# The sample rows of an input projection as one fp32 unit on two halves of the array, and another order of the first requests

## The chip, the cores and the metric

The kernel runs on the 8 cores of one Trainium2 chip, the same program on each with its own share of the rows. Each core has TensorE (PE), VectorE (DVE), ScalarE (ACT), GpSimd (POOL) and SyncE (SP), 16 DMA engines, an SBUF and a PSUM of 8 banks. The metric is the device time of the slowest core, in microseconds.

## The reference

One step of a hybrid encoder layer for two groups that share weights: 1024 prompt rows and 64 sample rows, model width 2048, all in fp32.

```python
mod = silu(c) @ w_ada + b_ada                  # per group: shift, scale, gate
h = x * (1 + scale) + shift
qa, ka, va, ga, qb, kb, vb, gb, qi, ki, wi = split(h @ w_in)
oa = sliding_window_attention(qa, ka, va)      # with sinks and a relative bias
score = sum_over_heads(relu(qi @ ki.T) * wi)   # indexer
ob = attention over the top-k keys by score    # 256 for prompt rows, 144 for sample rows
y = concat(oa * silu(ga), ob * silu(gb)) @ w_out
x = layer_norm(ALPHA * x + gate * y)
```

Returned are the rows x of both groups and their keys and values ka, va, kb, vb, ki.

## The kernel before

Each core owns 128 prompt rows and 8 of the 64 sample rows, as queries. Keys and values of group b and the index keys (kb, vb, ki: 320 columns, `KVB`) it makes for all 1024 prompt rows and the 64 sample rows; ka and va (256 columns, `KVA`) only for its own tile of 128 prompt rows, the tile ahead of it, and the sample rows; qi and wi (4 x 130 columns, `QW`) only for its own rows.

**Blocks.** The width of 2048 is walked in 8 blocks p of two row tiles of 128 (`NP`, `PK`). A block brings four adaLN chunks of 1 MB, one chunk `first` of w_in columns (2 x 1096 columns) and one x block (2 x 1096 columns: 896 columns of other prompt rows, 64 sample rows from `X_SMP` = 896, 8 own sample rows, 128 own prompt rows). All weights pass through a ring of six buffers. SP issues in the order of `CHUNKS`: four adaLN chunks, then `first`, then x; each request waits until the chunk six places ahead has been used (`load_chunk`, L407 to L417), an x block until the splits and copies of the block two ahead are done (`load_x`, L419 to L424). Ahead of all of it SP issues c_t and the three inputs of the bias lines (L400 to L402).

**Within a block.** TensorE makes the adaLN rows of block p + 1 (`mod_step`, L1005) between the units of block p and turns them into columns (`mod_turn`, L1013); VectorE copies them (`mod_rows`, L709, `mod_columns`, L718). ScalarE then modulates x in place, in the order 896 prompt columns, 72 sample columns, 128 own columns, for each of the two row tiles (`modulate`, L478), and rounds w_in into `w_hi` (`hi_of`, L469); POOL (VectorE in block 0) makes the rest `w_lo` (`lo_of`, L389). VectorE splits x into a rounded part and a rest (`split_h`, L728 and L730); POOL copies the own rows to `h_rows` (`keep_rows`, L649).

**Units.** TensorE then runs 15 units a block into four PSUM banks in turn. First `own_sample_unit` (L1049, "quarter unit" below): qi and wi of the 8 own sample rows, plain fp32, from `h_rows`, on four column groups of the array. Then 14 `kv_unit`s (L1032 to L1034) in the order of `UNITS`: KVB columns of 8 prompt tiles and then of the sample rows (unit 8), two of qi and wi of the own rows, KVA columns of three tiles, the sample rows last (unit 13). A kv unit is three matmuls of rounded fp32 (hi*hi, hi*lo, lo*hi) for each of two row tiles; on sample rows it has 64 columns of the array. VectorE adds each unit's bank to the sum kept in SBUF (`keep`, L740 in block 0, L743 after) and counts `kv_read`; a unit waits for the keep four units ahead of it. VectorE's program is one list: after keep 7 comes the split of the next x block's first row tile, after keep 10 that of the second (`SPLIT_UNITS`; 11 and 13 in block 6); the adaLN copies come after keeps 2 and 3 (8 and 9 in block 6).

**After block 6** TensorE makes the first 14 of 16 steps of two projection tiles (`project`, L1126; 136 moving columns, plain fp32), then block 7, and between its units four side steps that turn keys and indexer queries (`AFTER_UNIT`): `ki` 0 after unit 8, `ki` 4 after 10, `qi` after 12, `small` (sample keys and queries) after 13. ScalarE copies each out of PSUM (L506 to L515) and reads the tiles (L539, L540). From tile 2 on the indexer's logits (L1101) are woven into the projections, VectorE sums the scores and takes the top-k (L903, L905), and attention, the gate and the output projection (L1160) follow.

## Time and profile before

| | |
|---|---|
| median of 2 runs | 486.35 us (485.93 to 486.76) |
| the profiled execution | 485.64 us |
| its span, core 7 of 8 (479.3 to 483.9 us) | 483.9 us |
| PE busy | 434.4 us (90%) |
| PE weight loads busy | 361.7 us (75%) |
| DVE busy | 286.5 us (59%) |
| ACT busy | 142.0 us (29%) |
| POOL busy | 101.4 us (21%) |
| HBM read | 126.48 MB |
| chain that ended last | PE 63%, DMA 20%, DVE 9% of the span |

Times in rows are microseconds from the start of the span; an instruction's line is that of the kernel before. Busy shares are means over stages with different limits, so a stage is read from its own stretch. A matmul's row gives its time in the pipe, and matmuls overlap: the time that one takes from the next is the difference of two starts. A plain fp32 matmul stands as two records.

### The profile page before, as it was taken

To read this page: it belongs to the slowest core of one execution; us is meant where nothing else is said; L and a number is where in the kernel's file an instruction comes from. 1 tells how busy PE (TensorE), PEld (TensorE's weight loads), DVE (VectorE), ACT (ScalarE), POOL (GpSimd) and SP (SyncE) were. 2 spreads that over 40 slices of the span, in tenths; PEclk is the share of its full clock that TensorE was granted. 3 is DMA by queue.
4 is the path that set the end of the run, shared out by engine and by line. 5 is a ranking of instruction groups with operands and counts; after the bars stand their busy time and mean duration, and the time that the engine had idled before them with its cause. 6 is when DMAs were issued, how large, how long until landed. Compare 5 with 4: busy or idle time off the path is not lost.

```text
span 483.9 us, 10071 instructions; the slowest of 8 cores (479.3 to 483.9 us)
## 1 busy us (share of the span) xinstructions
PE 434.4 (90%) x4241; PEld 361.7 (75%) x4241; DVE 286.5 (59%) x563; ACT 142.0 (29%) x278; POOL 101.4 (21%) x95
## 2 busy tenths in 40 slices
PE   5539697897977999999999999999999999999990
PEld 1228586786967789759999999998555547999990
DVE  4153645646366454589999998889775632122226
ACT  1042240412404120443212523110756444100115
POOL 0012340513415130040011122100132221001811
PEclk9999899998999999999999999999999999999996
DMA  7999999999999995385799999977799977099503
GB/s 186 317 330 323 338 328 326 334 329 333 334 330 340 329 320 194 122 270 184 272 281 300 304 280 290 246 241 253 213 277 287 336 251 284 1 312 334 226 0 92
DMA packets 25180, 128.78 MB, mean 266 GB/s; under 512 B 2992, under 2 KB 10112, under 8 KB 10672
## 3 DMA queue, kind: packets, MB, share of 16 engines
q1 hardware_dynamic: 19088, 121.87, 75.1%
q10 hardware_dynamic: 6048, 6.28, 6.7%
q8 instruction: 33, 0.54, 0.4%
q14 instruction: 11, 0.09, 0.1%
HBM read 126.48 MB, written 1.66 MB: 265 GB/s over the span
## 4 chain that ended last, share of the span: by engine, by line
PE 63%; DMA 20%; DVE 9%; issue 3%; ACT 3%; SPq 1%; POOL 1%; DVEq 0%
PE psum L1126 20%; DMA rows_plain<-in_x_t 20%; PE psum L1160 12%; PE psum L1230 4%; PE psum L1005 4%; PE psum L1032 4%; PE psum L1168 3%; PE psum L1256 3%; PE psum L1033 3%; PE psum L1034 3%; DVE rows_plain L905 2%; DVE kept L903 2%; PE psum L1203 2%; PE psum L1101 2%; ACT rows_plain L478 2%
## 5 line engine op out<-in xcount | busy, mean ns | idle before, releaser
L1126 PEld LDWEIGHTS psum<-kept 128*128 128x128 f32 x1024 | 120.6, 190 | 8.7 <-issue 7.7
L1126 PE MATMUL psum<-kept 128*128 128x136 f32 x1024 | 125.0, 281 | 0.0
L1032 PE MATMUL psum<-weights_rounded,rows_rounded 128*128 128x320 f32 (+3 forms) x224 | 74.2, 331 | 20.0 <-DVE kept L743 12.9
L743 DVE TENSOR_TENSOR kept<-kept,psum 128x320 f32<-128x320 f32 (+3 forms) x98 | 43.5, 460 | 49.9 <-PE psum L1034 49.8
L1033 PE MATMUL psum<-weights_rounded,rows_rounded 128*128 128x320 f32 (+3 forms) x224 | 69.0, 308 | 0.0
L1034 PE MATMUL psum<-weights_rounded,rows_rounded 128*128 128x320 f32 (+3 forms) x224 | 68.9, 308 | 0.0
L1032 PEld LDWEIGHTS psum<-weights_rounded,rows_rounded 128*128 128x128 f32 (+1 forms) x224 | 41.9, 187 | 29.7 <-DVE kept L743 11.5
L1160 PE MATMUL psum<-scoring_plain,kept 128*128 128x136 f32 x512 | 60.5, 279 | 0.0
L1160 PEld LDWEIGHTS psum<-scoring_plain,kept 128*128 128x128 f32 x512 | 59.7, 190 | 0.3 <-issue 0.3
L675 POOL TENSOR_SCALAR weights_plain<-weights_plain,kept 128x256 f32<-128x256 f32 (+3 forms) x34 | 26.5, 787 | 148.3 <-DVE kept L871 78.8
L389 POOL TENSOR_TENSOR weights_rounded<-kept,weights_rounded 128x1096 fp32r<-128x1096 f32 x14 | 35.7, 2571 | 94.6 <-ACT weights_rounded L469 94.6
L903 DVE MAX8 kept<-rows_plain 128x8 f32<-128x1024 f32 (+1 forms) x50 | 52.9, 1057 | 1.2
L905 DVE MATCH_REPLACE8 rows_plain<-kept,rows_plain 128x1024 f32<-128x1024 f32 (+1 forms) x50 | 52.1, 1041 | 0.0
L469 ACT ACTIVATE weights_rounded<-kept 128x1096 fp32r<-128x1096 f32 x16 | 17.0, 1111 | 90.3 <-DMA kept<-in_w_first 90.3
L1005 PE MATMUL psum<-kept 128*2 128x128 f32 x1024 | 38.2, 294 | 4.9 <-DMA kept<-in_w_ada_first 3.9
L1033 PEld LDWEIGHTS psum<-weights_rounded,rows_rounded 128*128 128x128 f32 (+1 forms) x224 | 42.2, 188 | 0.2
L1034 PEld LDWEIGHTS psum<-weights_rounded,rows_rounded 128*128 128x128 f32 (+1 forms) x224 | 42.1, 188 | 0.2
L478 ACT ACTIVATE rows_plain<-rows_plain,kept 128x896 f32<-128x896 f32 (+2 forms) x48 | 28.9, 680 | 39.6 <-DMA rows_plain<-in_x_t 32.5
L1005 PEld LDWEIGHTS psum<-kept 128*2 128x2 f32 x1024 | 24.8, 89 | 15.5 <-issue 6.9
L564 ACT ACTIVATE weights_plain<-psum 128x512 f32<-128x512 f32 x42 | 23.3, 595 | 41.3 <-PE psum L1230 37.7
L553 ACT ACTIVATE weights_plain<-weights_plain,kept 128x257 f32<-128x257 f32 (+3 forms) x34 | 27.4, 812 | 14.0 <-DVE kept L845 9.7
L943 DVE SCALAR_TENSOR_TENSOR rows_plain<-psum,kept,scoring_plain 128x8 f32<-128x8 f32 (+1 forms) x32 | 7.7, 284 | 36.3 <-PE psum L1160 36.3
(176 smaller groups left out, 426.5 us busy)
## 6 DMA issues: line engine op xcount, KB each, us to landing
kept<-in_w_tiles SPq DMA_DIRECT2D x48, 1024.0 KB, 9.5
kept<-in_w_ada_first SPq DMA_DIRECT2D x32, 1024.0 KB, 17.3
kept<-in_w_ada_gate SPq DMA_DIRECT2D x16, 1024.0 KB, 7.2
rows_plain<-in_x_t SPq DMA_DIRECT2D x8, 1096.0 KB, 25.0
kept<-in_w_first SPq DMA_DIRECT2D x8, 1096.0 KB, 21.4
weights_plain<-bias_lines ACTq DMA_DIRECT2D x16, 256.0 KB, 8.0
scoring_plain<-in_x_rows ACTq DMA_DIRECT2D x1, 1088.0 KB, 10.6
kept<-in_consts SPq DMA_DIRECT2D x1, 992.5 KB, 9.9
```

The source lines that it names most:

```text
L389: engine.tensor_tensor(w_lo[v % SS], raw, w_hi[v % SS].bitcast(F32), ALU.subtract).then_inc(lo_ready, 1)
L478: ins = act.activation(x[:, i, a:b], x[:, i, a:b], ACT.Identity, bias=m[:, i, w:w + 1], scale=m[:, PK + i, w:w + 1])
L553: ins = act.activation(v, v, ACT.Exp, scale=-1.0, bias=stat[:, i, w:w + 1], accum_out=stat[:, i, 2 + w:3 + w])
L743: dve.tensor_tensor(dst, dst, src, ALU.add).then_inc(kv_read, 1)
L903: dve.max(top, sc).then_inc(step, 1)
L905: dve.match_replace(sc, top, sc, TAKEN).then_inc(step, 1)
L1005: ins = pe.matmul(bank(6 + p % 2)[32 * j:32 * j + 2, 0:P], c_t[:, 2 * k:2 * k + 2], w[:, P * j:P * j + P], start=(k == 0), stop=(k == KT - ...
L1032: pe.matmul(Z, hi, w_hi[f][:, c:c + n], start=(i == 0), stop=False)
L1033: pe.matmul(Z, hi, w_lo[f][:, c:c + n], start=False, stop=False)
L1034: ins = pe.matmul(Z, lo, w_hi[f][:, c:c + n], start=False, stop=(i == PK - 1))
L1126: ins = pe.matmul(tile_psum(t)[:, 0:ROWS], w[:, P * k:P * k + P], h_rows[:, k, :], start=(k == 0), stop=(k == KT - 1))
L1160: ins = pe.matmul(out_psum(t)[:, 0:ROWS], w[:, P * k:P * k + P], mixed[:, k, :], start=(k == 0), stop=(k == KT - 1))
```

## The change

The 64 sample rows leave `UNITS`, so a block has 12 kv units (0 to 7 KVB of the prompt tiles, 8 and 9 qi and wi, 10 and 11 KVA of two tiles). A new `sample_unit` follows the quarter unit ahead of them: 576 columns KVB + KVA of the raw chunk as two halves of 288 (`HALF_S`), the first on PSUM rows 0 to 63 and the second on rows 64 to 127, plain fp32, from the modulated x itself. Its sum lies on 128 rows; in block 7 VectorE copies the part on rows 64 to 127 to its places on rows 0 to 63 (`smp_moved`). The quarter unit too reads the modulated x, not `h_rows`. ScalarE modulates the sample columns first and counts them (`hs_ready`), and both leading units wait for that count instead of POOL's `h_kept`. Splits, adaLN copies and side steps get new places in the shorter list; `small` and `qi` change places, `wis` is copied with `qi`. SP's reuse of a `first` buffer and of an x buffer waits for the new unit. The four small first requests go from SP's to ScalarE's queue, ahead of ident and b_col; TensorE waits for the Silu of c behind the bias lines' matmuls instead of ahead of them.

```diff
 XC = X_ROWS + ROWS
-X_AT = [P * s for s in range(OWN)] + [X_ROWS + OWN_S, X_SMP]
-UNITS = [(s, 0, KVB) for s in range(SLOTS + 1)] + [(OWN, KVB + KVA + i * 2 * QW, 2 * QW) for i in range(2)] \
-    + [(s, KVB, KVA) for s in (PREV, OWN, SMP)]
+X_AT = [P * s for s in range(OWN)] + [X_ROWS + OWN_S]
+HALF_S = (KVB + KVA) // 2
+UNITS = [(s, 0, KVB) for s in range(SLOTS)] + [(OWN, KVB + KVA + i * 2 * QW, 2 * QW) for i in range(2)] \
+    + [(s, KVB, KVA) for s in (PREV, OWN)]
 NU = len(UNITS)
-BLOCK_UNITS = NU + 1
+BLOCK_UNITS = NU + 2
 KV_BANKS = 4
-ROW_UNIT, TURN_UNIT = [2] * 6 + [8], [3] * 6 + [9]
-SPLIT_UNITS = [(7, 10)] * 6 + [(11, 13)]
+ROW_UNIT, TURN_UNIT = [2] * 6 + [7], [3] * 6 + [8]
+SPLIT_UNITS = [(7, 9)] * 6 + [(10, 11)]
...
-    return BLOCK_UNITS * p + 1 + u
+    return BLOCK_UNITS * p + 2 + u
...
-AFTER_UNIT = {8: ("ki", 0), 10: ("ki", 4), 12: ("qi",), 13: ("small",)}
+AFTER_UNIT = {6: ("ki", 0), 8: ("ki", 4), 10: ("small",), 11: ("qi",)}
...
 SIDE_AT = {u: n for n, u in enumerate(SIDE_LIST)}
-SIDE_BANKS = {("ki", 0): (6,), ("ki", 4): (7,), ("qi",): (6,), ("small",): (7,), ("ssum",): (0, 1), ("ka",): (2,), ("own_v",): (3,),
+SIDE_BANKS = {("ki", 0): (6,), ("ki", 4): (7,), ("small",): (6,), ("qi",): (7,), ("ssum",): (0, 1), ("ka",): (2,), ("own_v",): (3,),
...
     modrow_ready, mod_turned, b_ready, mod_ready = (count(n) for n in ("modrow_ready", "mod_turned", "b_ready", "mod_ready"))
-    h_ready, h_hi, h_split, h_kept = (count(n) for n in ("h_ready", "h_hi", "h_split", "h_kept"))
+    hs_ready, h_ready, h_hi, h_split, h_kept = (count(n) for n in ("hs_ready", "h_ready", "h_hi", "h_split", "h_kept"))
...
     wi_ready = count("wi_ready")
-    kv_stored = count("kv_stored")
+    kv_stored, smp_moved = count("kv_stored"), count("smp_moved")
...
     def _(sp):
-        sp.dma_start(c_t, io["c_t"]).then_inc(c_loaded, 16)
-        for dst, name in ((relb, "rel_bias"), (onehot, "onehot"), (onehot_s, "onehot_s")):
-            sp.dma_start(dst, io[name]).then_inc(line_loaded, 16)
...
                     sp.wait_ge(lo_ready, PK * (m + 1))
-                    sp.wait_ge(kv_done, BLOCK_UNITS * m + 1)
+                    sp.wait_ge(kv_done, BLOCK_UNITS * m + 2)
...
                 sp.wait_ge(h_kept, PK * (p - 1))
+                sp.wait_ge(kv_done, BLOCK_UNITS * (p - 2) + 2)
...
+        act.dma_start(c_t, io["c_t"]).then_inc(c_loaded, 16)
+        for dst, name in ((relb, "rel_bias"), (onehot, "onehot"), (onehot_s, "onehot_s")):
+            act.dma_start(dst, io[name]).then_inc(line_loaded, 16)
...
             for i in range(PK):
-                for w, a, b in ((0, 0, X_SMP), (1, X_SMP, X_ROWS + OWN_S), (0, X_ROWS + OWN_S, XC)):
+                for w, a, b in ((1, X_SMP, X_ROWS + OWN_S), (0, 0, X_SMP), (0, X_ROWS + OWN_S, XC)):
                     ins = act.activation(x[:, i, a:b], x[:, i, a:b], ACT.Identity, bias=m[:, i, w:w + 1], scale=m[:, PK + i, w:w + 1])
+                    if a == X_SMP:
+                        ins.then_inc(hs_ready, 1)
...
             elif u[0] == "qi":
+                act.activation(cols(wis, 2), cols(qiw, QW)[:, :, P:QW], ACT.Copy, scale=IDX_HEADS ** -0.5)
...
                 act.activation(ktb_s[:, PAST:], B[:, SAMPLE:2 * SAMPLE], ACT.Copy)
-                act.activation(cols(wis, 2), cols(qiw, QW)[:, :, P:QW], ACT.Copy, scale=IDX_HEADS ** -0.5)
...
             act.wait_ge(kv_read, NP * BLOCK_UNITS)
+            act.wait_ge(smp_moved, 1)
...
             s, c, n = UNITS[u]
-            v = unit_at(p, u)
-            rows = SAMPLE if s == SMP else P
-            dst = kvb[0:rows, s, 0:n] if c == 0 else kva[0:rows, s - PREV, :] if c == KVB else qiw[:, c - KVB - KVA:c - KVB - KVA + n]
-            src = bank(v % KV_BANKS)[0:rows, 0:n]
+            dst = kvb[:, s, 0:n] if c == 0 else kva[:, s - PREV, :] if c == KVB else qiw[:, c - KVB - KVA:c - KVB - KVA + n]
+            keep_in(p, unit_at(p, u), dst, n)
+        def keep_in(p, v, dst, n):
+            src = bank(v % KV_BANKS)[:, 0:n]
...
         for p in range(NP):
-            v = BLOCK_UNITS * p
-            dve.wait_ge(kv_done, v + 1)
-            if p == 0:
-                dve.tensor_copy(qiw_s, bank(v % KV_BANKS)[:, 0:QW]).then_inc(kv_read, 1)
-            else:
-                dve.wait_ge(kv_read, v + 1 - BLOCK_UNITS)
-                dve.tensor_tensor(qiw_s, qiw_s, bank(v % KV_BANKS)[:, 0:QW], ALU.add).then_inc(kv_read, 1)
+            keep_in(p, BLOCK_UNITS * p, qiw_s, QW)
+            keep_in(p, BLOCK_UNITS * p + 1, kvb[:, SMP, 0:HALF_S], HALF_S)
+            if p == NP - 1:
+                dve.wait_ge(kv_read, BLOCK_UNITS * p + 2)
+                dve.tensor_copy(kvb[0:SAMPLE, SMP, HALF_S:KVB], kvb[SAMPLE:P, SMP, 0:KVB - HALF_S])
+                dve.tensor_copy(kva[0:SAMPLE, 2, :], kvb[SAMPLE:P, SMP, KVB - HALF_S:HALF_S]).then_inc(smp_moved, 1)
...
                     high_keys(AFTER_UNIT[u - 1])
-        high_keys(("small",))
...
         pe.wait_ge(psum_zeroed, 1)
-        pe.wait_ge(c_silu, 1)
...
                 pe.wait_ge(lo_ready, PK * (p + 1))
-                if p == 0:
-                    pe.wait_ge(lines_ready, 1)
...
                 pe.wait_ge(kv_read, v + 1 - KV_BANKS)
-            rows = SAMPLE if s == SMP else P
-            Z = bank(v % KV_BANKS)[0:rows, 0:n]
+            Z = bank(v % KV_BANKS)[:, 0:n]
...
                 a = X_AT[s]
-                hi, lo = xh[p % 2][:, i, a:a + rows], xl[p % 2][:, i, a:a + rows]
+                hi, lo = xh[p % 2][:, i, a:a + P], xl[p % 2][:, i, a:a + P]
...
             v = BLOCK_UNITS * p
-            pe.wait_ge(h_kept, PK * (p + 1))
+            pe.wait_ge(hs_ready, PK * (p + 1))
...
                     c = W1 * i + KVB + KVA + QW * j
-                    ins = pe.matmul(bank(v % KV_BANKS)[32 * j:32 * j + OWN_S, 0:QW], h_rows[:, PK * p + i, 0:OWN_S], w[:, c:c + QW],
+                    ins = pe.matmul(bank(v % KV_BANKS)[32 * j:32 * j + OWN_S, 0:QW], xs[p % 2][:, i, X_ROWS:X_ROWS + OWN_S], w[:, c:c + QW],
                                     start=(i == 0), stop=(i == PK - 1), tile_position=(0, 32 * j))
+            ins.then_inc(kv_done, 1)
+        def sample_unit(p):
+            w = ring[CHUNK_AT["first", p] % RING]
+            v = BLOCK_UNITS * p + 1
+            if p:
+                pe.wait_ge(kv_read, v + 1 - KV_BANKS)
+            for i in range(PK):
+                for h in range(2):
+                    c = W1 * i + HALF_S * h
+                    ins = pe.matmul(bank(v % KV_BANKS)[SAMPLE * h:SAMPLE * h + SAMPLE, 0:HALF_S], xs[p % 2][:, i, X_SMP:X_ROWS], w[:, c:c + HALF_S],
+                                    start=(i == 0), stop=(i == PK - 1), tile_position=(0, SAMPLE * h))
...
             if n == 0:
-                pe.wait_ge(more_loaded, 16 * MORE)
...
             elif u == ("ki", 4):
+                pe.wait_ge(more_loaded, 16 * MORE)
                 pe.wait_ge(kv_read, unit_at(NP - 1, OWN) + 1)
+            elif u == ("small",):
+                pe.wait_ge(smp_moved, 1)
             elif u == ("qi",):
-                pe.wait_ge(kv_read, unit_at(NP - 1, 10) + 1)
+                pe.wait_ge(kv_read, unit_at(NP - 1, 9) + 1)
...
         lines()
+        pe.wait_ge(c_silu, 1)
...
             own_sample_unit(p)
+            sample_unit(p)
...
+        pe.wait_ge(h_kept, EARLY_K)
...
         own_sample_unit(NP - 1)
+        sample_unit(NP - 1)
...
+        pe.wait_ge(h_kept, KT)
```

## Rows read from the trace of the kernel before

**Rows 1.** Stage table, core 7: stretch, engines' busy time, granted clock, DMA share, GB/s

```profile
140.00:150.00 10.00, 10.00 (x162) 8.87 (x151) 3.44 (x9) 2.13 (x2) 1.82 (x1) 1.00 0.96 324
155.00:160.00 5.00, 4.09 (x32) 3.46 (x32) 4.75 (x10) 0.00 (x0) 0.62 (x1) 0.66 0.97 336
159.00:177.00 18.00, 18.00 (x226) 13.86 (x219) 6.71 (x17) 3.87 (x5) 5.04 (x2) 1.00 0.96 318
190.00:195.00 5.00, 5.00 (x40) 4.90 (x40) 2.92 (x6) 0.59 (x1) 0.00 (x0) 1.00 0.06 23
```

**Rows 2.** Timeline of ScalarE, core 7: start, us, line, what [idle before, releaser]

```profile
150.57 3.61 ACT L478 ACTIVATE rows_plain<-rows_plain,kept 128x896 f32<-128x896 f32 x6 [1.53 <-DMA rows_plain<-in_x_t]
166.03 2.13 ACT L469 ACTIVATE weights_rounded<-kept 128x1096 fp32r<-128x1096 f32 x2 [11.85 <-DMA kept<-in_w_first]
175.25 3.61 ACT L478 ACTIVATE rows_plain<-rows_plain,kept 128x896 f32<-128x896 f32 x6 [7.09 <-DVE kept L718]
```

**Rows 3.** Spans and granted clock of the fastest and the slowest core

```profile
core 0: 479.3 us, clock 0.984
...
core 7: 483.9 us, clock 0.982
```

**Rows 4.** Timeline of ScalarE, core 0

```profile
146.07 3.61 ACT L478 ACTIVATE rows_plain<-rows_plain,kept 128x896 f32<-128x896 f32 x6 [1.39 <-DMA rows_plain<-in_x_t]
...
170.47 3.61 ACT L478 ACTIVATE rows_plain<-rows_plain,kept 128x896 f32<-128x896 f32 x6 [5.35 <-DVE kept L718]
```

**Rows 5.** Timeline of SP's requests at the start, core 7

```profile
0.74 0.39 SPq L400 DMA_DIRECT2D kept<-in_c_t  x1
...
2.57 2.23 SPq L417 DMA_DIRECT2D kept<-in_w_ada_first  x4
```

**Rows 6.** Stage table, core 7, at the start

```profile
2.00:3.00 1.00, 0.00 (x0) 0.00 (x0) 0.52 (x2) 0.99 (x2) 0.00 (x0) 1.00 0.70 108
3.00:4.00 1.00, 0.00 (x0) 0.00 (x0) 1.00 (x1) 0.20 (x1) 0.00 (x0) 1.00 0.63 41
```

**Rows 7.** Chain that ended last, core 7, in order of time: start, us, what

```profile
245.06 11.32 PE psum L1126 x96
...
359.20 1.90 PE psum L1256 x32
```

**Rows 8.** Timeline of TensorE at the opening of block 6, core 7

```profile
155.91 0.58 PE L1032 MATMUL psum<-weights_rounded,rows_rounded 128*128 128x256 f32 x1 [2.54 <-DVE kept L743]
...
158.43 0.41 PE L1034 MATMUL psum<-weights_rounded,rows_rounded 128*64 128x256 f32 x1
158.77 0.75 PE L1049 MATMUL psum<-kept 128*8 128x130 f32 x16
159.45 0.41 PE L1032 MATMUL psum<-weights_rounded,rows_rounded 128*128 128x320 f32 x1
```

**Rows 9.** Timeline of TensorE around the sample units of blocks 6 and 7

```profile
173.30 0.40 PE L1005 MATMUL psum<-kept 128*2 128x128 f32 x8
...
176.71 0.28 PE L1032 MATMUL psum<-weights_rounded,rows_rounded 128*64 128x256 f32 x1
...
177.41 6.65 PE L1126 MATMUL psum<-kept 128*128 128x136 f32 x56
...
191.76 0.31 PE L1032 MATMUL psum<-weights_rounded,rows_rounded 128*64 128x320 f32 x1
...
192.63 0.60 PE L1076 MATMUL psum<-kept 128*64 128x128 f32 x4
```

**Rows 10.** Timeline of VectorE around the split of block 6, core 7

```profile
155.38 1.14 DVE L743 TENSOR_TENSOR kept<-kept,psum 64x320 f32<-64x320 f32 x3
...
157.20 1.30 DVE L730 TENSOR_TENSOR rows_rounded<-rows_plain,rows_rounded 128x1096 fp32r<-128x1096 f32 x1
```

**Rows 11.** Timeline of ScalarE ahead of the first logit, core 7

```profile
197.03 0.60 ACT L510 ACTIVATE scoring_plain<-psum 128x512 f32<-128x512 f32 x1 [1.28 <-PE psum L1082]
...
198.83 0.27 ACT L540 ACTIVATE rows_plain<-psum 128x128 f32<-128x128 f32 x1
```

## The prediction

> **What bounds the kernel now.** I read the spans of the cores first, then the stage table, then the timelines of the engines around the places where the stages meet. The kernel has two parts. Up to about 150 us it walks the eight input blocks while the transfers run without a gap: the DMA share is 0.96 of the core's sixteen engines at 140 to 150 us [rows 1]. From then on TensorE has the work and the transfers wait for ring buffers: by 190 to 195 us the DMA share is 0.06, and TensorE is busy for the whole of those 5 us [rows 1]. The seam is the landing of the last-but-one x block (block 6), which ScalarE starts to modulate at 150.57 us on the slowest core [rows 2]. Block 7's modulation, at 175.25, no longer waits for a transfer but for VectorE's line 718, that is, for adaLN columns that TensorE makes between the units of block 6 [rows 2].
>
> How stiff is all that follows? Core 7 modulates block 7 at 175.25 and ends at 483.9, so 308.65 us later [rows 2, 3]; core 0 does so at 170.47 and ends at 479.3, 308.83 later [rows 3, 4]. What a core gains ahead of that place it keeps to the end, and what it loses too. So I cost the change up to about 199 us, where the first logits are multiplied, and carry the sum through unchanged.
>
> **The start.** SP issues four small loads first, at 0.74 us and on, and the first adaLN chunk at 2.57 [rows 5]. The change gives the small ones to ScalarE's queue, so the chunk can be issued at about 0.74: 1.83 us earlier. The bytes are the same, and as the transfers set the time of x block 6, all blocks shift with them. But the small loads aren't free: between 2 and 4 us the DMA share is 0.70 and 0.63 at only 108 and 41 GB/s [rows 6], so their packets hold the engines for about 0.70 + 0.63 = 1.3 us, time that the chunk would now share with them. Bounds: 1.83 (nothing lost) and 1.83 - 1.3 = 0.5 (all of it lost). I take 1.2, the middle. The Trainium skill, "Trainium Kernel Development and Optimization", Key Constraints, says that requests from several issuing engines run on the same 16 DMA engines, so that a second issuer saves issue time only; by that rule the gain is the 1.83 at most and the sum below 4.1 in place of 3.5, and no trace here shows the two queues mixed at the start. The constants for the bias lines may land later than now, and TensorE's first work with them; I cost that at nothing, since what sets block 6 is the transfer queue, which stays full through the blocks [rows 1]; without that cover it would cost what it is late, about the 1.3 us above. ScalarE's four requests put off its Silu by the same 1.83, which the bias lines, now ahead of the wait for it, cover.
>
> **The opening of block 6.** Sample rows were two of 14 units of each block, three rounded passes on half an array. They go, and one plain fp32 unit goes ahead of the block: 2 row tiles x 2 halves = 4 matmuls of 288 columns. Its price: fp32 matmuls of 136 columns come at 11.32 us for 96 records, two records each, so 0.236 us [rows 7]; 288 columns make 0.236 x 288/136 = 0.50. Are two halves run side by side? The 16 matmuls on 64 columns of the array at line 1256 take 1.90 us, 0.24 for two [rows 7]; by the rate above one of 128 columns alone takes 0.22. So two pairs take 1.0 us, by the dearer rate 0.24 x 288/128 = 0.54 a pair 1.1, and I take 1.1. If the halves ran one after the other it would be 2.1. The skill's page "TensorEngine Tiling (Array Packing)", Key Properties, says that a change of tiling mode drains TensorE; by that rule the added step from quarters to halves costs something once a block, which no row here shows alone; it would be added to the 1.1.
>
> Where does it land? In block 5's last units TensorE waits, since VectorE is in the split of block 6: units resume at 155.91, and the last of twelve matmuls starts at 158.43, so 0.21 to 0.23 us each, against 0.70/6 = 0.12 for the same form later [rows 8, 9]; the granted clock of 155 to 160 us is 0.66, part of it the lower of the two levels, 1.2 and 2.4 GHz [rows 1]. Block 6's quarter unit follows at 158.77, its first kv unit at 159.45 [rows 8].
> After the change four units of block 5 stand behind the split's start instead of six, and TensorE has four banks for them; so it comes to the small leading units without that wait, and waits there. They need only the sample columns, which ScalarE now modulates first, and a free bank: VectorE's first keep behind the split, 155.38 + 1.14/3 = 155.8 [rows 10]. At the low level the quarter unit takes about 1.1 and the new unit about 2.0 us: 158.9. VectorE, with two keeps instead of three ahead of the second split (1.14 x 2/3), has the split done about 0.38 earlier than 158.5 and one keep later frees the bank, 158.5 [rows 10]. TensorE is the later one: block 6's first kv unit at 159.0, a gain of 0.45. With a high clock VectorE would set 158.6, a gain of 0.85; with halves in turn at the low clock 2.0 more is paid, a loss of 1.5.
>
> SP's queue: the request that reuses the w chunk's buffer waits for the new unit too. The quarter unit frees it after 158.77 now [rows 8], the new unit at 158.9 + 0.1 then; behind it stand the tiles' chunks, and the transfers still have w and x of block 7 to bring, w until 166.03 [rows 2]. Nothing, then; if that queue were empty, the 0.1 to 1 us by which block 6 opens later in the worse cases.
>
> **Block 6 itself.** From 159.45 to 177.41 TensorE runs without a wait: it is busy for all 18.00 us between 159 and 177, at a clock of 1.00 [rows 1]. The change takes both sample units out: 177.41 - 176.71 = 0.70 for the one and 192.63 - 191.76 = 0.87 for the other, read in block 7 where nothing is mixed in [rows 9]. 1.57 us, in full: the adaLN chunks that it meets earlier have landed, since block 7's w chunk, queued behind them, is there by 166.03, when ScalarE rounds it [rows 2], and TensorE's last adaLN step starts at 173.30 now [rows 9] and, on the same front, 1.3 earlier then. A switch less between kv units and adaLN steps may add 0.2.
>
> **Block 7.** Ahead of it TensorE makes the early parts of two tiles (177.41 to 184) [rows 9], which cover the modulation and the splits; with the front 2 us earlier on both sides that cover stays. Then the quarter unit, the new unit (1.1) and 12 units in place of 14: 1.57 - 1.1 = 0.45 gained; between -0.55 (halves in turn) and 0.6. VectorE's two added copies (64 rows to the other half; an estimate: no more than two keeps) hide behind that: VectorE needs about 0.4 a unit [rows 10] and TensorE 0.87.
> The side steps change order: "qi", not "small", now stands last. Before the first logit TensorE waits for ScalarE's read of tile 0, 198.83 + 0.27 = 199.10, which follows the "small" copies [rows 11]. Now it follows the copies of wis and of 128x512 qi, 0.60 us [rows 11]: I estimate 0.2 later, between 0 and 0.3. Behind that wait stand tile 2 and all logits, so it counts in full.
>
> **The sum.** 1.2 + 0.45 + 1.6 + 0.45 - 0.2 = 3.5 us. The profiled execution took 485.64 (its span 483.9 and 1.7 around it), so 482.1; it lies 0.7 below the median of the runs, 486.35, which would give 482.85. I say 482.4, between the two, and give the rivals on that footing.
>
> **Rivals.**
> (1) The start gives nothing, because the chunk and the small loads share the engines or the first descriptors are slow anyhow (the rate of 41 GB/s is far from full): 2.3 gained, 483.7. For it speaks the busy share of [rows 6]; against it, that the four requests ahead of the chunk are gone from its queue in any case [rows 5].
> (2) The two halves of the new unit run in turn. Then block 6 opens 1.5 late and block 7 loses 0.55: 1.2 - 1.5 + 1.6 - 0.55 - 0.2 = 0.55 gained, 485.4. Against it, line 1256 [rows 7].
> (3) TensorE doesn't drop to the low level ahead of block 6, as the leading units fill its wait: 0.4 more by VectorE's bound; 482.0. Against it, that VectorE holds the first bank until 155.8 either way.
> (4) The other side: the half-width fp32 unit leaves TensorE at the low level on into block 6. A kv unit then takes 0.87 x 0.21/0.12 = 1.5 us, 0.65 more, and the two adaLN steps between units slow down too; at 0.7 a unit the 3.5 are eaten at the fifth unit, and through all twelve it would be 8.4 - 3.5 = 4.9 us slower: 490.9. Against it: after a wait as long, with the quarter unit in the same place, the clock is 1.00 from 159 us on [rows 1].
> That the kernel's end doesn't follow its front at all (VectorE's top-k being the bound by itself) is spoken against by the cores: 308.65 against 308.83 [rows 2, 3, 4].
>
> **How the numbers follow.** The forecast 0.60, its own range 481.3 to 483.6; rival 1 0.14, rival 2 0.09, rival 3 0.10, rival 4 0.05, something unnamed 0.02. The range of 8 in 10 takes in rival 3 with the best of the other bounds (1.83 at the start, 0.2 of switches, 0.6 in block 7, nothing at the logits: 5.1 gained, 480.9) and reaches towards rival 2: 480.8 to 485.2. Two per cent, which is about what a measurement of this kernel can tell from no change, is 9.7 us; the sum is about a third of that and rival 4 about half of it, so only something unnamed goes past it, or a low level that lasts beyond block 6. So faster 0.02, same 0.95, slower 0.03.
>
> **What would show it.** The first adaLN chunk issued at about 0.8 us and x block 6 modulated about 1.2 earlier (149.4 on a like core); the new unit's 8 records in about 1.1 us at full clock; block 6's first kv unit to the early tiles in 16.3 us in place of 17.96; block 7's modulation near 172.5; from there to the end about 307.7, which is 308.65 less 0.70 (block 6's second sample unit) and what block 7 and the logits bring. Wrong would be: x block 6 at the same time as before, the new unit at 2 us, an idle stretch of TensorE ahead of block 7's leading units, or a low granted clock in 160 to 175 us.

## The result, and the profile after

The changed kernel takes 481.23 us (median) where the kernel before takes 484.97 on the same chip: a ratio of 0.9913, 95% interval 0.9892 to 0.9935. Three more comparisons on other chips gave 0.9944 (0.9917 to 0.9971), 0.9936 (0.9913 to 0.9959) and 0.9919 (0.9889 to 0.9949). Times each chip's own time of before, these are 4.2, 2.8, 3.1 and 3.9 us, 3.5 in the mean. That is less than 2%, and each interval still leaves no change well outside. Some executions of any kernel here run at a lower granted clock and several per cent longer (537.29 us, one of these eleven), and the ratios leave them out.

The profiled execution took 480.6 us. From its page, after: the span, busy times, and the chain that ended last.

```profile
span 478.8 us, 10001 instructions; the slowest of 8 cores (475.5 to 478.8 us)
...
PE 430.1 (90%) x4209; PEld 354.0 (74%) x4209; DVE 287.0 (60%) x557; ACT 141.9 (30%) x278; POOL 100.9 (21%) x95
...
PE 69%; DMA 12%; DVE 11%; issue 3%; ACT 2%; POOL 1%; ACTq 0%; DVEq 0%; SPq 0%
```

PE's busy time falls by 4.3 us, its weight loads by 7.7. That isn't the gain itself: only what lies where TensorE is the bound counts. The chain has PE at 69% and DMA at 12% where it had 63% and 20%: on core 2 it leads back through two of the x transfers, on core 7 before through four. Core 2's x block 6 comes 5 us earlier than core 7's did [rows 2]. The slowest core is core 2 now, not the one whose x block 6 lands last (core 6). Core 2's start in SP's timeline, then the three marks in ScalarE's timeline that answer to [rows 2]:

```profile
0.74 2.03 SPq L414 DMA_DIRECT2D kept<-in_w_ada_first  x4
```

```profile
145.38 3.61 ACT L479 ACTIVATE rows_plain<-rows_plain,kept 128x72 f32<-128x72 f32 x6 [0.36 <-DMA rows_plain<-in_x_t]
161.37 2.13 ACT L470 ACTIVATE weights_rounded<-kept 128x1096 fp32r<-128x1096 f32 x2 [12.38 <-DMA kept<-in_w_first]
170.66 3.61 ACT L479 ACTIVATE rows_plain<-rows_plain,kept 128x72 f32<-128x72 f32 x6 [7.17 <-DVE kept L722]
```

The first adaLN chunk is asked for at 0.74 us where it was 2.57 [rows 5]. From block 7's modulation to the end core 2 takes 478.8 - 170.66 = 308.14 us; core 7 took 308.65 before.

The opening of block 6 in TensorE's timeline, after, core 2 (it answers to [rows 8]):

```profile
151.69 1.05 PE L1050 MATMUL psum<-kept,rows_plain 128*8 128x130 f32 x16 [3.14 <-DVE kept L749]
152.67 2.19 PE L1063 MATMUL psum<-kept,rows_plain 128*64 128x288 f32 x8
154.79 0.64 PE L1033 MATMUL psum<-weights_rounded,rows_rounded 128*128 128x320 f32 x1
155.22 0.47 PE L1034 MATMUL psum<-weights_rounded,rows_rounded 128*128 128x320 f32 x1
...
157.65 0.42 PE L1033 MATMUL psum<-weights_rounded,rows_rounded 128*128 128x320 f32 x1
157.91 0.31 PE L1034 MATMUL psum<-weights_rounded,rows_rounded 128*128 128x320 f32 x1
```

And on core 0 of the same execution:

```profile
151.60 0.63 PE L1050 MATMUL psum<-kept,rows_plain 128*8 128x130 f32 x16 [0.82 <-DVE kept L749]
152.16 1.19 PE L1063 MATMUL psum<-kept,rows_plain 128*64 128x288 f32 x8
154.24 0.39 PE L1033 MATMUL psum<-weights_rounded,rows_rounded 128*128 128x320 f32 x1 [0.89 <-DVE kept L749]
```

Two different openings. Core 2 waits 3.14 us for a bank and comes out of it at the low level: the new unit takes 154.79 - 152.67 = 2.1 us, the first kv unit still runs at about 0.27 a matmul, and 0.15 comes only in the second. Core 0 waits 0.82 in one piece, runs the new unit at full clock, and then waits 0.89 more for VectorE's keep. The stage tables, core 2 and then core 0, say the same in the granted clock (the column ahead of the DMA share):

```profile
150.00:155.00 5.00, 3.31 (x25) 1.46 (x26) 4.77 (x9) 0.00 (x0) 1.37 (x2) 0.58 0.97 325
155.00:160.00 5.00, 5.00 (x49) 3.68 (x50) 1.34 (x3) 0.00 (x0) 0.00 (x0) 0.74 1.00 336
160.00:172.00 12.00, 12.00 (x154) 9.46 (x153) 4.55 (x11) 3.46 (x4) 5.04 (x2) 1.00 0.99 332
```

```profile
150.00:155.00 5.00, 3.29 (x36) 2.22 (x35) 4.95 (x9) 0.22 (x1) 1.00 (x1) 1.00 0.99 341
```

Block 7 and the first logit on core 2, TensorE's timeline, after:

```profile
178.69 0.63 PE L1050 MATMUL psum<-kept,rows_plain 128*8 128x130 f32 x16
179.25 1.19 PE L1063 MATMUL psum<-kept,rows_plain 128*64 128x288 f32 x8
180.38 0.41 PE L1033 MATMUL psum<-weights_rounded,rows_rounded 128*128 128x320 f32 x1
...
192.35 1.09 PE L1142 MATMUL psum<-kept 128*128 128x136 f32 x8
193.53 1.13 PE L1117 MATMUL psum<-scoring_plain 64*128 64x512 f32 x4
```

The new unit takes 180.38 - 179.25 = 1.13 us at full clock, no idle stretch ahead of it.

**All cores, many profiles.** One profile is one execution, and the landing of x block 6 differs by several us from one to the next. So the table below takes means over the eight cores of each, from ScalarE's and TensorE's timelines and the spans: the modulation of x block 6 (x6), from there to block 6's first kv unit, from x6 to block 7's modulation (m7), and from m7 to the end.

| profile | x6 | to first kv | to m7 | m7 to end |
|---|---|---|---|---|
| before | 147.81 | 9.09 | 24.95 | 308.94 |
| e1_requests_only | 144.61 | 8.63 | 24.44 | 308.95 |
| e1b_requests | 145.53 | 8.44 | 24.29 | 308.95 |
| changed | 146.22 | 8.33 | 23.18 | 308.06 |
| c1_changed | 145.49 | 8.60 | 23.84 | 307.88 |
| c2_changed | 143.07 | 8.70 | 23.49 | 307.96 |
| e2_unit_only | 144.44 | 9.02 | 24.11 | 307.90 |
| e2b_unit | 146.19 | 8.13 | 22.91 | 308.00 |
| e3_same_half | 144.13 | 9.38 | 24.15 | 308.71 |
| e8_fill_14 | 144.59 | 8.46 | 23.09 | 307.98 |

The first three have the units of before, the next five the new ones. Their means: to the first kv unit 8.72 against 8.56 (0.16 gained), to m7 24.56 against 23.51 (1.05), to the end 308.95 against 307.96 (0.99). The unit is worth 1.05 + 0.99 = 2.0 us by that, and the last column is stiff to 0.2.

The 0.16 is not stiff: like profiles differ there by 0.7 to 0.9 us. What varies is VectorE's first cast of the split of x block 6, which takes 1.10 to 2.91 us over the 24 cores with the units of before and 0.72 to 3.10 over the 40 with the new ones (means 1.78 and 1.84), and its start. Counted from the end of that cast the spread is gone on the cores that keep a granted clock of 1.00 over the 12 us after x6. There the first kv unit follows 4.85 us later with the units of before (19 of 24 cores, one of them 4.93) and 4.46 later with the new ones (24 of 40): 0.39 gained. The cast in VectorE's timeline and the kv unit in TensorE's, before, core 5, then the cast after, core 0, whose kv unit is shown above at 154.24:

```profile
149.99 1.66 DVE L728 CAST rows_rounded<-rows_plain 128x1096 fp32r<-128x1096 f32 x1
156.50 0.39 PE L1032 MATMUL psum<-weights_rounded,rows_rounded 128*128 128x320 f32 x1 [0.84 <-DVE kept L743]
```

```profile
148.50 1.28 DVE L732 CAST rows_rounded<-rows_plain 128x1096 fp32r<-128x1096 f32 x1
```

That is 156.50 - 151.65 = 4.85 and 154.24 - 149.78 = 4.46. From the first kv unit to the early tiles such cores take 17.9 us before and 16.1 after. On the other cores, 5 of 24 and 16 of 40, the opening or the first units of block 6 mostly take longer; over all cores the gain from the end of the cast to the first kv unit is 0.35.

### The profile page after: what moved, and what is told of

Its sections match the earlier page's. It is cut to its first block, busy times and chain, and to the rows that moved or that the text cites. A ratio compares the mean times of both kernels' runs of the same rounds, so it can differ in the third digit from the quotient of the medians.

```text
span 478.8 us, 10001 instructions; the slowest of 8 cores (475.5 to 478.8 us)
## 1 busy us (share of the span) xinstructions
PE 430.1 (90%) x4209; PEld 354.0 (74%) x4209; DVE 287.0 (60%) x557; ACT 141.9 (30%) x278; POOL 100.9 (21%) x95
## 4 chain that ended last, share of the span: by engine, by line
PE 69%; DMA 12%; DVE 11%; issue 3%; ACT 2%; POOL 1%; ACTq 0%; DVEq 0%; SPq 0%
PE psum L1142 20%; PE psum L1180 12%; DMA rows_plain<-in_x_t 10%; PE psum L1009 6%; PE psum L1033 4%; PE psum L1250 4%; PE psum L1034 3%; PE psum L1035 3%; PE psum L1188 3%; PE psum L1276 3%; DVE rows_rounded L732 2%; DVE rows_plain L910 2%; DVE kept L908 2%; PE psum L1223 2%; DMA scoring_plain<-in_onehot_s 2%
## 5 line engine op out<-in xcount | busy, mean ns | idle before, releaser
L1033 PE MATMUL psum<-weights_rounded,rows_rounded 128*128 128x320 f32 (+2 forms) x192 | 63.7, 332 | 6.7 <-DVE weights_rounded L390 4.3
L1034 PE MATMUL psum<-weights_rounded,rows_rounded 128*128 128x320 f32 (+2 forms) x192 | 59.0, 308 | 0.0
L1035 PE MATMUL psum<-weights_rounded,rows_rounded 128*128 128x320 f32 (+2 forms) x192 | 59.0, 307 | 0.0
L1033 PEld LDWEIGHTS psum<-weights_rounded,rows_rounded 128*128 128x128 f32 x192 | 37.3, 194 | 18.3 <-issue 12.7
L479 ACT ACTIVATE rows_plain<-rows_plain,kept 128x72 f32<-128x72 f32 (+2 forms) x48 | 28.9, 680 | 31.0 <-DVE kept L722 22.8
L1034 PEld LDWEIGHTS psum<-weights_rounded,rows_rounded 128*128 128x128 f32 x192 | 37.6, 196 | 0.0
L1035 PEld LDWEIGHTS psum<-weights_rounded,rows_rounded 128*128 128x128 f32 x192 | 37.4, 195 | 0.0
L1009 PE MATMUL psum<-kept 128*2 128x128 f32 x1024 | 36.5, 292 | 0.0
## 6 DMA issues: line engine op xcount, KB each, us to landing
kept<-in_consts SPq DMA_DIRECT2D x1, 992.5 KB, 10.2
```

Source lines behind the costliest of these rows:

```text
L479: ins = act.activation(x[:, i, a:b], x[:, i, a:b], ACT.Identity, bias=m[:, i, w:w + 1], scale=m[:, PK + i, w:w + 1])
L1009: ins = pe.matmul(bank(6 + p % 2)[32 * j:32 * j + 2, 0:P], c_t[:, 2 * k:2 * k + 2], w[:, P * j:P * j + P], start=(k == 0), stop=(k == KT - ...
L1033: pe.matmul(Z, hi, w_hi[f][:, c:c + n], start=(i == 0), stop=False)
L1034: pe.matmul(Z, hi, w_lo[f][:, c:c + n], start=False, stop=False)
L1035: ins = pe.matmul(Z, lo, w_hi[f][:, c:c + n], start=False, stop=(i == PK - 1))
```

## The experiments

The theory: two gains that add, about 1.2 us at the start because the transfers set x block 6, and about 2.3 from the unit, its halves side by side. Against it: all of it from one of the two; halves in turn; and, from the profile after, that the low clock at the opening (theory D in the expectations) or VectorE sets what is left.

**The start alone, the unit alone.** e1_requests_only is the kernel before with the requests and the Silu's wait moved:

```diff
-        sp.dma_start(c_t, io["c_t"]).then_inc(c_loaded, 16)
-        for dst, name in ((relb, "rel_bias"), (onehot, "onehot"), (onehot_s, "onehot_s")):
-            sp.dma_start(dst, io[name]).then_inc(line_loaded, 16)
+        act.dma_start(c_t, io["c_t"]).then_inc(c_loaded, 16)
+        for dst, name in ((relb, "rel_bias"), (onehot, "onehot"), (onehot_s, "onehot_s")):
+            act.dma_start(dst, io[name]).then_inc(line_loaded, 16)
```

e2_unit_only is the changed kernel with the same lines put back. e1b_requests and e2b_unit are the same two on another chip, beside the changed kernel (c1_changed).

> The kernel before with one part of the change: c_t and the three inputs of the bias lines are requested by ScalarE's queue, and TensorE waits for the Silu behind the bias lines. Theory A (the transfers set the time of x block 6, so an earlier first chunk shifts everything): 0.5 to 1.8 us faster than before, 1.2 as I took it; from the eight cores' landings of x block 6 (mean 147.8 before, 146.2 after) rather 1.6. Rival B (the start gives nothing): within 0.4 us of before. Rival C (the late bias lines, whose matmuls start at 11.8 instead of 5.3 us, cost something later): slower than before.

> The changed kernel with the four small requests back on SP, ahead of the first adaLN chunk, and the wait for the Silu back ahead of the bias lines; the new unit and all that belongs to it stays. Theory A: 2.1 to 2.6 us faster than before (the sum without the start's term), so the two parts add up to the whole, 3.7 by the medians. Rival B (the start gives nothing): as fast as the changed kernel. Rival C: faster than the changed kernel.

> The kernel before with the first requests alone moved, again, beside the whole: 0.5 to 1.6 us faster than before (theory A), the lower end by the earlier ratio of 0.998.

> The changed kernel with the first requests where they were, again, beside the whole: 1.6 to 2.6 us faster than before; the rest up to the changed kernel is the start's term, 1.2.

> The changed kernel, beside its two parts in one call. If the parts add up, its gain over the kernel before is the sum of theirs: by the earlier comparisons 0.2% for the requests and 0.33% for the unit, so 0.5 to 0.6%. If the first comparison's 0.87% holds on every chip, 0.65% or more.

Measured: the requests alone 0.998 (0.9967 to 0.9993) and 0.9988 (0.997 to 1.0005), so 1.0 and 0.6 us; the unit alone 0.9967 (0.9946 to 0.9988) and 0.9956 (0.9938 to 0.9973), so 1.6 and 2.1. Beside the second pair the whole change gave 0.9936: 0.12% + 0.44% = 0.56% against 0.64%. The parts add within their intervals, and most of it, 1.6 of 2.6 and 2.1 of 2.7 us, belongs to the unit.

**The halves in turn.** e3_same_half keeps the unit but puts both halves on the same half of the array, so that the second overwrites the first and part of the sample rows' keys and values is lost.

```diff
-            for i in range(PK):
-                for h in range(2):
+            for h in range(2):
+                for i in range(PK):
...
-                    ins = pe.matmul(bank(v % KV_BANKS)[SAMPLE * h:SAMPLE * h + SAMPLE, 0:HALF_S], xs[p % 2][:, i, X_SMP:X_ROWS], w[:, c:c + HALF_S],
-                                    start=(i == 0), stop=(i == PK - 1), tile_position=(0, SAMPLE * h))
+                    ins = pe.matmul(bank(v % KV_BANKS)[0:SAMPLE, 0:HALF_S], xs[p % 2][:, i, X_SMP:X_ROWS], w[:, c:c + HALF_S],
+                                    start=(i == 0), stop=(i == PK - 1), tile_position=(0, 0))
```

> The changed kernel with both halves of the new unit on the same 64 columns of the array, one after the other; the second overwrites the first, so the sample rows' keys and values are left out in part. It prices what running side by side is worth. Theory A (the two halves run side by side in the changed kernel): the new unit takes 2.1 instead of 1.1 us at the full clock; block 7 pays the 1.0 in full, block 6 pays only what VectorE's wait ahead of its first kv unit (0.89 us) doesn't cover, 0.1, on cores at the full clock, and up to 2 on a core at the low level: 1.1 to 2 us slower than the changed kernel. Rival B (they run one after the other already): no difference.

The ratio is 0.9978 (0.996 to 0.9997). The changed kernel did not run on that chip; its two parts there add to 0.53%, of which about 0.31%, 1.5 us, is then lost. TensorE's timeline of e3_same_half, core 2, block 7:

```profile
178.52 2.15 PE L1063 MATMUL psum<-kept,rows_plain 128*64 128x288 f32 x8
180.60 0.41 PE L1033 MATMUL psum<-weights_rounded,rows_rounded 128*128 128x320 f32 x1
```

2.08 us in place of 1.13: the halves do run side by side in the changed kernel, and in turn here. From m7 to the end the table has 308.71 against 307.96, so 0.75 of that 0.95 us comes through to the end. At the opening of block 6 it is 9.38 against 8.56, in a column that varies more.

**Do the transfers set x block 6?** e4_consts_first puts the 992.5 KB of constants ahead of all other requests of SP.

```diff
+        sp.dma_start(consts, io["consts"]).then_inc(more_loaded, 16)
...
-                for dst, name in ((consts, "consts"), (ktb_s[:, 0:PAST], "cache_bk_t"), (kta_s[:, 0:WIN], "cache_ak_t"), (adm, "adm")):
+                for dst, name in ((ktb_s[:, 0:PAST], "cache_bk_t"), (kta_s[:, 0:WIN], "cache_ak_t"), (adm, "adm")):
```

> The changed kernel with the load of consts (992.5 KB, otherwise after tile 1) as SP's very first request. It tells what sets the time of x block 6. Theory A (the transfers, without slack): 1.016 MB at 330 GB/s come ahead, so x block 6 lands 3.1 us later and the end is 3.1 us later than in the changed kernel, about 484.3. Rival B (TensorE's and VectorE's own chain through the blocks sets it, transfers have slack): under 1 us later.

x6 moves to 147.59 in the mean of the cores, 3.0 to 3.5 behind the other three profiles of that chip (144.61, 144.44, 144.13), and the gain, 0.53% by the two parts on that chip, is gone: 1.0 (0.9983 to 1.0017). A megabyte ahead of the queue is paid at block 6. What the table can't show is the 1 us of the requests themselves, as x6 of like kernels differs by 3 us between profiles. Block 1 shows it. ScalarE's modulation of x block 1 starts at 47.48, 46.70 and 47.28 us in the mean of the cores where SP has the four requests (before, e2_unit_only, e2b_unit), and at 46.08, 46.41, 46.91, 46.23 and 45.99 where ScalarE has them (e1_requests_only, e1b_requests, changed, c1_changed, c2_changed): 0.83 earlier in the mean. ScalarE's timelines, e2b_unit and c1_changed, both core 5:

```profile
47.01 3.61 ACT L480 ACTIVATE rows_plain<-rows_plain,kept 128x72 f32<-128x72 f32 x6 [1.41 <-DMA rows_plain<-in_x_t]
```

```profile
46.12 3.61 ACT L479 ACTIVATE rows_plain<-rows_plain,kept 128x72 f32<-128x72 f32 x6 [0.90 <-DMA rows_plain<-in_x_t]
```

That these 0.83 us last to block 6 is argued from e4_consts_first; no trace shows it.

**The bias lines, late at the start.** TensorE's first matmuls and the last of its adaLN steps for block 0, before (core 7) and after (core 2):

```profile
5.31 1.43 PE L983 MATMUL psum<-scoring_plain 32*16 32x383 f32 x2 [5.31 <-DMA scoring_plain<-in_onehot_s]
...
20.08 1.89 PE L1005 MATMUL psum<-kept 128*2 128x128 f32 x32 [1.33 <-DMA kept<-in_w_ada_first]
```

```profile
11.84 1.43 PE L988 MATMUL psum<-scoring_plain 32*16 32x383 f32 x2 [11.84 <-DMA scoring_plain<-in_onehot_s]
...
17.08 5.62 PE L1009 MATMUL psum<-kept 128*2 128x128 f32 x128
```

The bias lines start 6.5 us later, but the adaLN steps end only 0.7 later (22.70 against 21.97): before, they waited for one chunk after the other, and now they run through. e7_lines_later puts them, and VectorE's copies of them, behind block 0's adaLN steps. It ran on a chip on which the kernel before takes 498.8 us, beside the changed kernel again (c0_changed_again) and two more below.

```diff
-        lines()
...
             pe.wait_ge(c_silu, 1)
...
+        lines()
```

> The changed kernel itself, on the chip of the next three, as their yardstick. By its first comparison 0.65 to 1.1% faster than the kernel before. If the parts tried one by one (0.2% for the requests, 0.33% for the unit) tell the whole, 0.55%; if the two help each other, more.

> The changed kernel with the bias lines' matmuls and copies behind block 0's adaLN rows and columns instead of ahead of them, so that the late landing of their inputs (11.8 us in the changed kernel, 5.3 before) can't hold up block 0. My step 'costed at nothing, the transfer queue covers it': block 0's modulation comes 1 to 2 us earlier, x block 6 and the end do not move: within 0.4 us of the changed kernel. Rival C (the lateness is paid at the end): 1 us or more faster.

Of e7_lines_later one execution is comparable, 495.33 us beside a median of 495.93 over seven of the changed kernel, and it settles nothing. What speaks for no cost is block 1: in all five profiles with late lines named above, its modulation waits for the x transfer on every core, and it comes 0.83 us earlier than with the lines in time.

**x ahead of w.** To give VectorE's split more time, e6_x_first loads the x block ahead of the `first` chunk and modulates ahead of the rounding.

```diff
+            if kind == "first" and i:
+                load_x(i)
...
-            if kind == "first" and i:
-                load_x(i)
...
+            modulate(p)
...
-            modulate(p)
```

> The changed kernel with each x block requested ahead of its w chunk instead of behind it, and ScalarE modulating x ahead of rounding w. If transfers set the time of x block 6 without slack, it lands 1.122 MB at 330 GB/s = 3.4 us earlier, and w that much later. The chain from x to block 6's first kv unit takes 7.6 to 9.4 us now; the chain from w (rounding 1.1, POOL's rest 2 x 2.5) some 6.5, so the opening would be set by w: 3.4 - (8.3 - 6.5) leaves 1.5 to 1.8 us faster than the changed kernel. Rival (VectorE's split, slowed by POOL beside it, sets it either way): within 0.5 us. TensorE would wait longer ahead of block 6, so more cores may fall to the lower level, which would take 1 to 2 back.

1.0435 (1.0395 to 1.0474): 22 us slower than the kernel before, where a gain of 1.5 to 1.8 on the changed kernel was expected. ScalarE's and VectorE's timelines, e6_x_first, core 2:

```profile
67.88 3.62 ACT L479 ACTIVATE rows_plain<-rows_plain,kept 128x72 f32<-128x72 f32 x6 [18.49 <-DVE kept L722]
...
91.92 3.61 ACT L479 ACTIVATE rows_plain<-rows_plain,kept 128x72 f32<-128x72 f32 x6 [18.41 <-DVE kept L722]
```

```profile
73.92 2.37 DVE L732 CAST rows_rounded<-rows_plain 128x1096 fp32r<-128x1096 f32 x1
76.33 3.47 DVE L734 TENSOR_TENSOR rows_rounded<-rows_plain,rows_rounded 128x1096 fp32r<-128x1096 f32 x1
```

Every block now takes 24 us (91.92 - 67.88) in place of about 20, and the modulation waits for adaLN columns, no longer for a transfer. The two steps of VectorE's second split, which now run beside POOL's pass over w (72.65 to 78.64), take 3.8 us more than the 0.72 and 1.30 of the same two in the changed kernel. That is about what a block grew by; no run tried it by itself.

**TensorE's wait filled.** e5_fill_wait puts six plain fp32 matmuls into an unused bank ahead of block 6's quarter unit; e8_fill_14 puts 14.

```diff
+            if p == NP - 2:
+                for _ in range(14):
+                    pe.matmul(bank(4)[:, 0:P], ident, ident, start=True, stop=True)
```

> The changed kernel with six plain fp32 matmuls of 128 columns (ident by ident into the unused bank 4, 0.22 us each, 1.4 in all) ahead of block 6's quarter unit, where TensorE waits 0.2 to 3.1 us for VectorE. Theory D (the lower clock level at block 6's opening, which some cores fall to in this wait and pay 1 to 3 us for, sets the slowest core): the granted clock over the 12 us after x block 6 is 1.00 on nearly all cores, no core needs more than 24 us from x block 6 to block 7's modulation, and the kernel is 0.5 to 1.5 us faster than the changed one. Rival E (the level doesn't depend on that wait, or the slowest core is set by its transfers alone): as fast as the changed kernel, or up to 0.5 us slower for the added work.

> The changed kernel with six fp32 matmuls of 128 columns in TensorE's wait ahead of block 6's quarter unit, again. The earlier comparison ran on a chip whose granted clock was near 0.9 in all stages, so it couldn't tell. Theory D: no core at the lower level in the 12 us after x block 6, no core over 24 us from there to block 7's modulation; as the slowest core decides, 0.5 to 1.5 us faster than the changed kernel beside it. Rival E: within 0.4 us of it.

> The changed kernel as the yardstick of the next one: 0.55 to 0.85% faster than the kernel before by the three earlier comparisons; in its profile two to five of the eight cores below a clock of 1.00 in the 12 us after x block 6, and those with 24 us or more from there to block 7's modulation, the others with 22 to 24.

> The changed kernel with 14 instead of 6 fp32 matmuls of 128 columns (3.2 us at the full clock) ahead of block 6's quarter unit. With six, the cores that fell to the lower level still waited 2.3 to 2.5 us there; 14 leave no more than 0.7 of that. Theory D: all cores keep a clock of 1.00 over the 12 us after x block 6, the slowest takes under 24 us from there to block 7's modulation, and the kernel is 0.5 to 1.5 us faster than the changed one beside it, although cores with a short wait lose up to 1.5. Rival E (a core falls to the lower level whether TensorE waits there or not): as many cores below 1.00, and the kernel as fast as the changed one or up to 1 us slower.

Six matmuls: two executions are comparable on the first chip (e5_fill_wait), too few for a ratio. On the next (e5b_fill_wait) 0.9931 (0.991 to 0.9952) against 0.9936 for the changed kernel, so no difference; three of its eight cores still ran below full clock after x6. Fourteen: TensorE's timeline, e8_fill_14, core 2:

```profile
147.90 3.29 PE L1154 MATMUL psum<-kept 128*128 128x128 f32 x28
151.82 0.63 PE L1050 MATMUL psum<-kept,rows_plain 128*8 128x130 f32 x16 [0.63 <-DVE kept L749]
152.38 1.19 PE L1063 MATMUL psum<-kept,rows_plain 128*64 128x288 f32 x8
154.46 0.39 PE L1033 MATMUL psum<-weights_rounded,rows_rounded 128*128 128x320 f32 x1 [0.89 <-DVE kept L749]
```

No core of e8_fill_14 fell: the granted clock of the 12 us after x6 is 1.00 on all eight. In the profiles of the changed kernel it is below 1.00 on two (changed), five (c1_changed) and two (c2_changed) cores, down to 0.72. So the low level comes with TensorE's wait ahead of the leading units: with the wait filled, no core falls. The length of that wait does not settle it alone. In the three profiles of the changed kernel the nine cores below 1.00 waited 1.91 to 3.48 us, the fifteen others 0.14 to 3.05. The longest of those, c1_changed, core 0, in TensorE's timeline and in the stage table for the 12 us after x6:

```profile
151.30 0.63 PE L1050 MATMUL psum<-kept,rows_plain 128*8 128x130 f32 x16 [3.05 <-DVE kept L749]
```

```profile
144.50:156.50 12.00, 8.05 (x83) 6.49 (x81) 9.70 (x13) 3.61 (x6) 4.40 (x4) 1.00 1.01 341
```

With fourteen, the longest way from x6 to m7 shrinks too, to 23.76 us from 25.28, 25.71 and 24.92. But no gain in time shows: 0.994 (0.9918 to 0.9963) beside 0.9919 (0.9889 to 0.9949) for the changed kernel. As core 2 shows, VectorE's keep then ends last (0.89 of wait ahead of the kv unit), and on three cores, where no wait is left, the filling makes the first kv unit 0.12 to 0.22 us late. The intervals are 0.22% and 0.30% either way, so a gain of up to some 0.8 us is not excluded; the upper part of the 0.5 to 1.5 that theory D gave is. Where the rest of the slowest cores' 1 to 2 us goes stays open.

## Why the prediction was right, and where it was wrong

**The sum**: 3.5 us forecast, 2.8 to 4.2 in four comparisons, and the time of 481.23 lies in the range. That the mean is 3.5 too is in part luck. Measured term by term it is about 3.0: 0.6 to 1.0 for the start, 0.35 for the opening of block 6, 0.89 from there to m7 and 0.99 behind it.

**The yardstick failed**, and with it what the forecast amounts to. "Two per cent, which is about what a measurement of this kernel can tell from no change": the interval of the ratio is 0.22% either way, so a forecast of 0.7% was one of a measurable gain and should have been named so, and not as "same 0.95". The chances were drawn from a bound some nine times too wide.

**The start** (1.2, bounds 0.5 and 1.83): this term was too large. Timed, it is 0.6 and 1.0, and 0.83 at block 1. That the transfers set x block 6 is shown by e4_consts_first, the request's time by the trace. That the size lies towards the bound at which the small loads cost what they hold the engines fits, but no run separates that cost. Rival 1 falls, narrowly: e1b_requests does not exclude it, nor does the difference of c1_changed and e2b_unit (0.2%, about 0.3 either way); e1_requests_only and block 1 speak against it.

**The bias lines** were to be late by "about the 1.3 us above" and are late by 6.5. That they cost nothing fits what block 1 shows; the run that was to test it could not.

**The opening of block 6** (0.45): the step of the sum that failed. It had TensorE at the low level and as the later of the two engines, 1.1 and 2.0 us for the leading units, and at full clock from there. It was read on core 7 [rows 8, 10], one of two cores that are below 1.00 in the profile before. On the other six, as on core 5 above, TensorE at full clock waits 0.82 to 0.84 us for VectorE's keep ahead of the first kv unit already. With the new units 24 of 40 cores are at full clock, and there VectorE sets that unit again (core 0, 0.89). So what is gained is one keep less on VectorE, 0.39 (1.14/3 = 0.38 [rows 10]). That this is close to 0.45 is luck of size, and rival 3, which had VectorE as the later one, was too high as well: its 0.85 sets core 7 at the low level against a core at full clock. Most of the 16 others carry the low level past the leading units into the first kv units, a small piece of rival 4 that the sum put at nothing. On the changed kernel's nine such cores, block 6's first kv unit to the early tiles takes 16.2 to 17.4 us in place of 16.1.

When block 6 opens depends on the first cast. VectorE's and POOL's timelines, after, core 2:

```profile
147.27 2.60 DVE L732 CAST rows_rounded<-rows_plain 128x1096 fp32r<-128x1096 f32 x1 [1.04 <-ACT rows_plain L479]
149.91 1.30 DVE L734 TENSOR_TENSOR rows_rounded<-rows_plain,rows_rounded 128x1096 fp32r<-128x1096 f32 x1
151.12 0.75 DVE L749 TENSOR_TENSOR kept<-kept,psum 128x260 f32<-128x260 f32 x2
151.79 0.72 DVE L732 CAST rows_rounded<-rows_plain 128x1096 fp32r<-128x1096 f32 x1
```

```profile
144.16 5.13 POOL L390 TENSOR_TENSOR weights_rounded<-kept,weights_rounded 128x1096 fp32r<-128x1096 f32 x2 [13.72 <-ACT weights_rounded L470]
```

The same cast takes 2.60 us while POOL makes the rest of w until 149.29, and 0.72 behind it. How long it takes goes with how close behind w the x block lands, which differs from core to core with either kernel (means 1.78 and 1.84), so it is no effect of the change. The keeps behind it are two in place of three (0.75 against 1.14), as forecast.

**Block 6 itself** (1.57, and perhaps 0.2): on cores at full clock the first kv unit to the early tiles takes 17.9 us before and 16.1 after, 1.8 gained, so the two terms together. Ahead of m7 0.87 and the 0.2 were to show, and 1.13 does there (15.75 to 14.62). In the mean of all cores it is 1.05 - 0.16 = 0.89, since the cores at the low level take 15.45.

**Block 7 and the logits** (0.45 - 0.2): 0.99 in the last column less 0.70, if that is as it was read, is 0.29 against 0.25. Right, with the new unit at 1.13 us against 1.1. Rival 2 falls by that and by e3_same_half. ScalarE's timeline, core 2, shows the term of the logits as it was put, the read of tile 0 behind 0.58 us of qi:

```profile
192.66 0.58 ACT L514 ACTIVATE scoring_plain<-psum 128x512 f32<-128x512 f32 x1
...
193.19 0.28 ACT L543 ACTIVATE rows_plain<-psum 128x128 f32<-128x128 f32 x1
```

The first logit follows it at 193.53; the 0.2 itself was not measured alone. In block 7 the new unit starts 0.56 us behind the quarter unit, and both are followed without a gap. The Trainium skill, "TensorEngine Tiling (Array Packing)", Key Properties, says that a change of tiling mode drains TensorE; a price for that does not show in these rows.

**Rival 4** falls but for the piece above: from 160 us on the clock is 1.00 on core 2.

## What to carry to other kernels

Where one part of a kernel is stiff to 0.2 us (here from the last modulation to the end), cost a change up to its beginning and take the mean over cores and several profiles, since a landing that varies by 3 us hides a gain of 1. Before chances are given, ask how narrow the comparison's interval will be: a sum below 1% can be a clear result. Where two engines meet at a seam, read it on all cores before taking one as the case: here core 7 was one of two of eight at the low level, and on the others the other engine came last. And count from the last event that both kernels share: from the landing of x the spread of one cast hid a gain of 0.39 us, from the end of that cast all the cores at full clock but one gave it to 0.01 us.

## What the runs showed that was not expected

- Small loads in one queue beside megabyte loads in the other landed late here. The Silu on c_t, which ScalarE requests at 0.74 us, starts at 8.01 (2.97 before, from SP's queue). Part of that is ScalarE's table load, which follows its six requests (4.39 against 1.67), and 2.34 us are the wait for c_t itself. The fourth load, issued at 2.15, lets the lines start at 11.84:

```profile
0.74 0.42 ACTq L454 DMA_DIRECT2D kept<-in_c_t  x1
...
8.01 0.23 ACT L460 ACTIVATE kept<-kept 128x32 f32<-128x32 f32 x1 [2.34 <-DMA kept<-in_c_t]
```

  The Trainium skill, "Trainium Kernel Development and Optimization", Key Constraints, says that a second issuer saves issue time only. The gain of 0.6 to 1.0 us agrees, as it is below the 1.83 of issue time.
- The level of TensorE's clock differs from core to core in one execution: waits of 3.14 us (changed, core 2) and 0.82 us (core 0) stand at the same place of the same program, and only the first is followed by the low level. A wait of 3.05 us in another execution (c1_changed, core 0) is not.
- VectorE's 128x1096 cast takes 0.72 us alone and 2.37 to 2.60 beside POOL's pass over w in the rows shown; the subtraction that follows it 1.30 behind POOL's pass and 3.47 beside it.
